# Stick-breaking attention in groups of two head pairs

### What does this kernel compute?

```python
def block(args):
    q_blk, start = args
    ...
    z = jnp.einsum('bhqd,bhkd->bhqk', q_blk, kh).astype(jnp.float32) * scale
    mask = k_pos[None, :] < q_pos[:, None]
    log_keep = jnp.where(mask, jax.nn.log_sigmoid(-z), 0.0)
    between = lax.cumsum(log_keep, axis=3, reverse=True) - log_keep
    a = jnp.where(mask, jnp.exp(jax.nn.log_sigmoid(z) + between), 0.0)
    return jnp.einsum('bhqk,bhkd->bhqd', a.astype(vh.dtype), vh)
...
proj = h @ w_in
q, k, v, gate_b, gate_c, conv_h, pool_in = jnp.split(proj, SPLIT_POINTS, axis=-1)
...
return jnp.concatenate([attn, conv, pool], axis=-1) @ w_out
```

### What was edited?

The logits of pairs 0 and 1 become one group on TensorE, those of pairs 2 and 3 another, and in the same way the outputs. Within a group the wider matmuls come first, then the narrower ones. ScalarE takes Abs of both pairs, Exp of both, then Ln of both. The order of all three queues follows. The buffer of the exponentials moves to `xn`, which is free at that time; the separate buffer of the masked logs is dropped, and the remaining ones are doubled. The last lines of each function that only rename buffers are left out.

```diff
@@ buffers
-        z_abs = as_.take(2, CAUSAL)
-        z_ln = as_.take(2, CAUSAL)
-        z_lk = as_.take(2, CAUSAL)
-        z_a = as_.take(2, CAUSAL)
+        z_abs = as_.take(4, CAUSAL)
+        z_ln = as_.take(4, CAUSAL)
+        z_a = xn[:, :, :].rearrange("p t d -> p (t d)")[:, 0:4 * CAUSAL].rearrange("p (a b) -> p a b", a=4)
@@ TensorE
-                    def pair_logits(s):
...
+                    def logits(pairs):
+
+                        wait(pe, s_min, c0 + pairs[0])
+                        for s in pairs:
+                            for g in range(2):
+                                o = 64 * g
+                                mm(mid[2 * (s % 2) + g][:, 0:S], s_k[o:o + 64, s, 0:P], s_q[o:o + 64, s, :], start=True, stop=True)
+                        for s in pairs:
+                            for g in range(2):
+                                o = 64 * g
+                                last = mm(mid[2 * (s % 2) + g][:, S:CAUSAL], s_k[o:o + 64, s, P:S], s_q[o:o + 64, s, P:S],
+                                          start=False, stop=True, skip_group_check=True)
+                            last.then_inc(s_z, 1)
...
-                    def pair_out(s):
...
+                    def outs_of(pairs):
+
+                        pe.wait_ge(s_exp, c0 + pairs[-1] + 1)
+                        wait(pe, s_lo, c0 + pairs[0])
+                        for s in pairs:
+                            for g in range(2):
+                                h, a = 2 * s + g, 2 * (s % 2) + g
+                                mm((bank6, bank7)[s % 2][64 * g:64 * g + 64, 0:S], s_v[:, 0, h * AD:(h + 1) * AD], z_a[:, a, 0:S], start=True, stop=False)
...
                     half_slot(4, 0, bank)
                     pe.wait_ge(evac, evacs[0] - 1)
-                    pair_logits(0)
+                    logits((0, 1))
                     half_slot(4, 1, bank)
                     gemm_cols(b + 5, next_bank())
+                    gemm_cols(b + 6, next_bank())
                     pair_sums(0)
-                    pair_logits(1)
-                    gemm_cols(b + 6, next_bank())
-                    pair_out(0)
+                    pair_sums(1)
                     bank = next_bank()
                     half_slot(7, 0, bank)
-                    pair_sums(1)
                     pe.wait_ge(evac, evacs[0] - 1)
-                    pair_logits(2)
+                    logits((2, 3))
                     half_slot(7, 1, bank)
-                    pair_out(1)
+                    outs_of((0, 1))
                     gemm_cols(b + 8, next_bank())
+                    bank = next_bank()
+                    half_slot(9, 0, bank)
                     pair_sums(2)
-                    pair_logits(3)
-                    gemm_cols(b + 9, next_bank())
-                    pair_out(2)
+                    half_slot(9, 1, bank)
+                    pe.wait_ge(s_min, c0 + 3)
                     pe.wait_ge(s_lo, c0 + 2)
...
                 if kind == "stick":
-                    pair_out(3)
+                    outs_of((2, 3))
@@ ScalarE
+                        def exps(pairs):
+
+                            for s in pairs:
+                                sc.wait_ge(s_min, c0 + s + 1)
+                                wait(sc, s_out, c0 + s - 1)
+                                act_fn(z_a[:, 2 * (s % 2):2 * (s % 2) + 2, :], z_abs[:, 2 * (s % 2):2 * (s % 2) + 2, :], ACT.Exp).then_inc(s_exp, 1)
...
+                        def logs(pairs):
+
+                            done = 3 * (c0 + pairs[0])
+                            sides = [slice(2 * (s % 2), 2 * (s % 2) + 2) for s in pairs]
+                            for i, s in enumerate(pairs):
+                                sc.wait_ge(s_z, c0 + s + 1)
+                                if s >= 2:
+                                    sc.wait_ge(s_exp, c0 + s - 1)
+                                act_fn(z_abs[:, sides[i], :], down[s % 2][:, :].rearrange("p (a b) -> p a b", a=2)[:, :, 0:CAUSAL],
+                                       ACT.Abs).then_inc(s_abs, 1)
+                            for i in range(2):
+                                sc.wait_ge(s_abs, done + 1 + i)
+                                act_fn(z_abs[:, sides[i], :], z_abs[:, sides[i], :], ACT.Exp, scale=-1.0).then_inc(s_abs, 1)
+                            for i, s in enumerate(pairs):
+                                sc.wait_ge(s_abs, done + 3 + i)
+                                wait(sc, s_cs, c0 + s - 1)
+                                act_fn(z_ln[:, sides[i], :], z_abs[:, sides[i], :], ACT.Ln, bias=1.0).then_inc(s_abs, 1)
+
-                        pair_log(0)
                         high(b + 7)
-                        high(b + 8)
-                        pair_exp(0)
-                        pair_log(1)
+                        logs((0, 1))
+                        for j in (8, 9, 10):
+                            high(b + j)
+                        exps((0, 1))
+                        logs((2, 3))
                         pair_high(0)
-                        high(b + 9)
-                        pair_exp(1)
-                        pair_log(2)
-                        high(b + 10)
                         pair_high(1)
                         high(b + 11)
-                        pair_exp(2)
-                        pair_log(3)
-                        pair_high(2)
                         high(b + 12)
-                        pair_exp(3)
+                        exps((2, 3))
...
+                        pair_high(2)
                         pair_high(3)
@@ VectorE
+                        low(b + 7)
+                        slot_out(4)
+                        slot_out(5)
                         pair_keep(0)
-                        slot_out(4)
-                        low(b + 7)
-                        slot_out(5)
+                        pair_keep(1)
+                        low(b + 8)
+                        slot_out(6)
                         pair_min(0)
-                        low(b + 8)
-                        pair_keep(1)
-                        slot_out(6)
-                        pair_low(0)
                         pair_min(1)
                         low(b + 9)
-                        pair_keep(2)
                         slot_out(7)
                         low(b + 10)
+                        pair_keep(2)
+                        slot_out(8)
+                        pair_low(0)
                         pair_low(1)
-                        slot_out(8)
+                        pair_keep(3)
                         pair_min(2)
                         low(b + 11)
-                        pair_keep(3)
                         slot_out(9)
-                        pair_low(2)
```

More of the change, by code:

```diff
@@ L947, in pair_sums @@
                         for g in range(2):
-                            lk, z = z_lk[:, g, :], mid[2 * (s % 2) + g]
+                            lk, z = z_ln[:, 2 * (s % 2) + g, :], mid[2 * (s % 2) + g]
                             mm(z[:, 0:S], tri, lk[:, 0:S], start=False, stop=True, skip_group_check=True)
@@ L952, in pair_sums @@
                         last.then_inc(s_cs, 1)
-                    def pair_out(s):
[L955 to L963, removed]
+                    def outs_of(pairs):
[6 more added lines that the diff above has]
+                        for s in pairs:
+                            for g in range(2):
+                                h, a = 2 * s + g, 2 * (s % 2) + g
+                                last = mm((bank6, bank7)[s % 2][64 * g:64 * g + 64, P:S], s_v[:, 1, h * AD:(h + 1) * AD], z_a[:, a, S:CAUSAL],
+                                          start=False, stop=True)
+                            last.then_inc(s_out, 1)
                     first_slots(u + 1, b, [next_bank() for t in range(T)])
@@ L1450, in pair_high @@
                             act_fn(m_hi[:, s, :], (bank6, bank7)[s % 2][:, 0:S], ACT.Copy).then_inc(s_hi, 1)
[L1452 to L1463, removed]
@@ L1960, in pair_min @@
                             for g in range(2):
-                                last = v.scalar_tensor_tensor(z_abs[:, g, :], cs[:, g, 0:CAUSAL], 0.0, cst("addmask"), ALU.min, ALU.add)
+                                last = v.scalar_tensor_tensor(z_abs[:, 2 * (s % 2) + g, :], cs[:, g, 0:CAUSAL], 0.0, cst("addmask"), ALU.min, ALU.add)
                             last.then_inc(s_min, 1)
@@ L1968, in pair_keep @@
                         def pair_keep(s):
-                            ve.wait_ge(s_abs, 3 * (c0 + s) + 3)
+                            ve.wait_ge(s_abs, 3 * (c0 + s - s % 2) + 5 + s % 2)
                             z = down[s % 2][:, :].rearrange("p (a b) -> p a b", a=2)
+                            ln = z_ln[:, 2 * (s % 2):2 * (s % 2) + 2, :]
                             for g in range(2):
-                                last = v.scalar_tensor_tensor(z_ln[:, g, :], z[:, g, 0:CAUSAL], 0.0, z_ln[:, g, :], ALU.max, ALU.add)
```

(25 more changed lines are left out.)

### What did one profiled run look like?

How to read it: one execution, slowest core, us unless ns; L and a number is a source line. 1 busy time by engine, 2 the same in 40 slices (tenths; PEclk the granted TensorE clock), 3 DMA queues, 4 the chain that set the end, 5 groups by cost and what they waited for, 6 DMA issues and landing times.

```text
span 1911.0 us, 27806 instructions
## 1 busy us (share of the span) xinstructions
PE 1899.2 (99%) x10665; PEld 1650.8 (86%) x10665; DVE 1284.9 (67%) x1327; ACT 1030.1 (54%) x1193; POOL 188.5 (10%) x162
## 2 busy tenths in 40 slices
PE   9999999999999999999999999999999999999998
PEld 8888899888888888888888889888888888988887
DVE  5866766766666677766676666676667666666665
ACT  5544564544554557644454446664455445665453
POOL 2800222100010000100010002210001000301000
PEclk9999999999999999999999999999999999999999
DMA  8655554555665543555566565465656556545652
GB/s 300 227 187 183 192 159 151 198 182 191 198 201 195 188 146 124 197 198 186 187 205 197 192 193 183 134 206 189 197 176 207 189 183 193 199 133 190 195 186 100
DMA packets 262277, 355.27 MB, mean 186 GB/s; under 512 B 9025, under 2 KB 230721, under 8 KB 262210
## 3 DMA queue, kind: packets, MB, share of 16 engines
q1 hardware_dynamic: 258754, 341.76, 54.8%
q0 software_dynamic: 3456, 12.58, 1.8%
HBM read 353.27 MB, written 1.05 MB: 185 GB/s over the span
## 4 chain that ended last, share of the span: by engine, by line
PE 87%; DVE 1%; ACT 1%; issue 1%; POOL 0%; DVEq 0%; POOLq 0%; ACTq 0%
PE down L597 27%; PE gate_banks L472 13%; PE up_banks L472 12%; PE gate_banks L477 7%; PE up_banks L477 6%; PE up_banks L539 4%; PE up_banks L456 3%; PE up_banks L457 3%; PE up_banks L458 3%; PE up_banks L545 2%; PE gate_banks L637 1%; PE gate_banks L667 0%; PE up_banks L487 0%; PE up_banks L489 0%; PE up_banks L488 0%
## 5 line engine op out<-in xcount | busy, mean ns | idle before, releaser
L1507 DVE TENSOR_TENSOR w_lo<-raw,w_hi 128x2048 fp32r<-128x2048 f32 x309 | 706.0, 2287 | 286.1 <-ACT w_hi L1083 286.0
L1083 ACT ACTIVATE w_hi<-raw 128x2048 fp32r<-128x2048 f32 (+1 forms) x321 | 610.5, 1902 | 211.2 <-PE down L597 177.1
L472 PE MATMUL gate_banks<-h_both,w_hi 128*128 128x512 f32 x1280 | 305.8, 391 | 0.0
L472 PEld LDWEIGHTS gate_banks<-h_both,w_hi 128*128 128x128 f32 x1280 | 235.6, 188 | 46.0
L472 PE MATMUL up_banks<-h_both,w_hi 128*128 128x512 f32 x1152 | 273.9, 390 | 0.0
L597 PE MATMUL down<-w_hi,m_hi 128*128 128x512 f32 x832 | 269.1, 394 | 1.4 <-DVE m_lo L1738 0.9
L597 PE MATMUL down<-w_lo,m_hi 128*128 128x512 f32 x832 | 265.4, 390 | 0.0
L597 PE MATMUL down<-w_hi,m_lo 128*128 128x512 f32 x832 | 265.1, 390 | 0.0
L472 PEld LDWEIGHTS up_banks<-h_both,w_hi 128*128 128x128 f32 x1152 | 215.6, 188 | 44.7
L597 PEld LDWEIGHTS down<-w_hi,m_lo 128*128 128x128 f32 x832 | 156.2, 188 | 33.3
L597 PEld LDWEIGHTS down<-w_lo,m_hi 128*128 128x128 f32 x832 | 156.3, 188 | 33.0
(11 more groups left out here) (250 smaller groups left out, 2134.8 us busy)
## 6 DMA issues: line engine op xcount, KB each, us to landing
raw<-in_ffn_w_gu SPq DMA_DIRECT2D x88, 1024.0 KB, 5.1
raw<-in_ffn_w_down SPq DMA_DIRECT2D x88, 1024.0 KB, 4.9
raw<-in_ffn_w_gate SPq DMA_DIRECT2D x44, 1024.0 KB, 5.3
raw<-in_ffn_w_up SPq DMA_DIRECT2D x44, 1024.0 KB, 5.3
raw<-in_w_in SPq DMA_DIRECT2D x20, 1024.0 KB, 5.5
raw<-in_ret_w_in SPq DMA_DIRECT2D x13, 1024.0 KB, 5.4
raw<-in_w_o SPq DMA_DIRECT2D x8, 1024.0 KB, 5.0
raw<-in_w_out SPq DMA_DIRECT2D x8, 1024.0 KB, 4.9
```

Source lines behind the costliest of these rows:

```text
L472: mm(banks[:, j * 2 * S:(j + 1) * 2 * S], w_hi[:, r, c:c + P], h_both[:, k, :, :].rearrange("p a b -> p (a b)"), start=(k == 0), stop=(k = ...
L1083: act_fn(w_hi[:, r, 0:width], raw[:, r, 0:width], ACT.Copy).then_inc(hi_ready, 1)
L1507: v.tensor_tensor(w_lo[:, r, 0:width], raw[:, r, 0:width], w_hi[:, r, 0:width].bitcast(f32), ALU.subtract).then_inc(lo_ready, 1)
```

### How fast was the old version?

| | |
|---|---|
| median of three runs | 1914.67 us |
| time of the profiled execution | 1912.87 us |
| its span | 1911.0 us |
| TensorE matmul busy | 1899.2 us (99%) |
| VectorE busy | 1284.9 us (67%) |
| ScalarE busy | 1030.1 us (54%) |
| mean granted TensorE clock | 1.00 |
| longest waits of TensorE after its start | 1.7, 0.9, 0.6, 0.5 us |

### Did it help?

New time over old: 1.0067, so slower.

The changed kernel takes 1926.07 us (median of six runs, 1925.01 to 1928.34) against 1913.17 us for the kernel before in the same comparison: a ratio of 1.0067, 95% interval [1.0056, 1.0077]. It is slower by 12.9 us.

A forecast was written before the change was run, and what follows sets the result against it. TensorE, busy 99% of the span, was taken to bound the kernel. 1914.7 + 10 (waits) - 3 (grouping) + 2 (clock) = 1923.7 us; predicted 1923.5 us, range 1918.5 to 1930.

The forecast's parts named there:

- TensorE bounds the stage, so what counts is what its queue gains or loses: Two stick-breaking sublayers: TensorE busy 99% of the span; fewer ScalarE table loads and freed VectorE time bring nothing.
- TensorE waits for a copy, a table load and two exponentials: Outputs of pairs 0 and 1: TensorE stands for tile 10's copy (1.91 us), load (1.28), exponentials (2 x 0.85); twice, +10 us.
- The lower clock behind the gaps: After the two new TensorE gaps of 5 us, the granted clock may fall for a short time: +2 us, an estimate.
- The grouping gains 3 us: Each sublayer loses four boundaries between pairs' groups and projection, and heads may overlap better: 0.2 to 0.6 us per group, eight groups.
- The later groups have slack: Groups after the outputs of pairs 0 and 1 in each sublayer: no added TensorE wait was counted for them.
- the starting value of 1914.7 us: The time from which the forecast's sum starts, before the lost and gained terms are added.

### Why was the prediction right, and which terms were off?

The kernel became slower by 12.9 us (1913.2 to 1926.1) because ScalarE's queue holds the rounded copy of weight tile 10 ahead of the exponentials of head pairs 0 and 1. That copy may start only when TensorE has finished tile 7, and the outputs of these pairs come on TensorE right behind tile 7. With the exponentials put ahead of that copy and nothing else changed, the kernel took 1912.0 us; with the ungrouped kernel's own exponential put behind that copy, it took 1925.9 us.

The steps of the prediction, one by one:

- *TensorE bounds the stage, so what counts is what its queue gains or loses.* Right. Its busy time moved by 1 us, ScalarE's fell by 12 us, and the time rose, with 11.8 us of new waits in TensorE's queue (9.9 and 1.9).
- *TensorE waits for a copy, a table load and two exponentials, 4.9 to 5.1 us in each of two sublayers: +10 us.* Right in mechanism and size: 4.95 us each, 9.9 us. It could be read from the kernel before, since the copy of tile 11 was seen waiting for TensorE there, and since the load and the exponential had durations.
- *The lower clock behind the gaps: +2 us.* The mechanism was right, the size was half of what it cost. The granted clock fell to 0.50 in the gap and stayed there for some 4 us of work behind it, in both sublayers, 1.9 us lost each time. With the gap filled by other matmuls the clock stayed at 1.00 and the kernel took 3.8 us less. The estimate had only one stretch at the end of the span to go by, where the mean was 0.94.
- *The grouping gains 3 us.* Right in size: with the two waits taken away by queue order alone the grouped kernel took 1910.2 us, 2.9 us less than the kernel before (interval 0.8 to 4.4). Two pairs' logits take 1.51 us in one group and took 0.86 us each in two, outputs 1.45 against 0.81 each; over both sublayers that is about 1.5 us. The rest lies at the edges between groups and in the sums, and no run took it apart. On the boundary the Trainium skill, "TensorEngine Tiling (Array Packing)", section "Key Properties", says that a change of the tiling mode drains TensorE. The trace agrees on the way in: 64-row logits start 0.21 us behind the last full-width matmul, and the sums, which keep the full width, 0.12. On the way out it does not tell: the first projection matmul takes 0.22 us to the next start behind the logits, but 0.20 behind the sums too, where the shape does not change, and a regular one 0.12.
- *The later groups have slack.* This holds for the later groups, but the logits of pairs 2 and 3, ahead of them, were left out of the sum. They now need the minima of both earlier pairs, and waited 0.94 us in each sublayer, 1.9 us in all. VectorE made the remainder of tile 8 first, which took 3.36 us there, with GpSimd operations overlapping it, instead of 2.29. With the minima ahead of the remainder the wait was gone and the kernel took 1.8 us less. Whether the order alone would have made the wait is open: the extra 1.07 us of the remainder is more than the 0.94 us of the wait.

The sum by the measured terms is 9.9 + 3.8 + 1.8 - 2.9 = 12.6 us, against 12.9 measured. The last two terms together are, by the way they were measured, the distance from the kernel with the exponentials put ahead (1912.0 us) to the kernel before. So the test of the sum is its first two terms: 13.7 us, against the 14.1 us that this one move took away. The forecast was a rise of about 9 us: the clock's term was mis-sized by 2 us, and a wait of 2 us was missed. That the time itself came out nearer, 1923.5 us forecast against 1926.1, is luck: the starting value of 1914.7 us lay 1.5 us above the 1913.2 measured with the change.

### What carries over to other kernels?

When steps of a pipeline are put into groups, write down for every queue what each entry waits for, and look for an entry that waits for another engine's work while something behind it in the queue is what that engine needs next; here the whole chain behind such an entry (copy, table load, two exponentials) became TensorE's wait, although ScalarE was busy for 53% of the span. Price a gap on TensorE with what follows it at the lower clock too: here 4.95 us of waiting cost about 6.9. A grouping that saves boundaries can be kept when the waits it makes are ordered away: here two moved lines turned 12.9 us lost into 2.9 us gained (interval 0.8 to 4.4).

### What did the runs show of the hardware?

VectorE and GpSimd held each other up. In the changed kernel the remainder of tile 8 on VectorE (both inputs in SBUF) took 3.36 us instead of 2.29, and the GpSimd operation that ran into it took 3.23 us; the second sublayer shows the same (3.35 and 3.23 us), and the same GpSimd operation took 1.27 us in the kernel before. The rows, rough as GpSimd's are, fit a turn-taking: GpSimd's earlier operation ended at 1200.95, the remainder ended 2.16 us later at 1203.11, and GpSimd's next one ended 1.15 us behind that.

```profile
1199.49 1.46 POOL L2141 TENSOR_TENSOR big<-big,const 128x512 f32<-128x512 f32 x1
1201.03 3.23 POOL L2142 TENSOR_TENSOR big<-big 128x512 f32<-128x512 f32 x1
```

The Trainium skill, "SBUF — State Buffer", section "Who interferes with whom", says that a VectorE instruction with two SBUF inputs contends with a GpSimd instruction that reads SBUF. The trace agrees. With the remainder moved behind the minima it no longer overlapped with GpSimd; the operation took 1.29 us on GpSimd and two remainders 4.48 us on VectorE. Whether the order without the contention would have made the wait of 0.94 us was not tried; by these rows, as an estimate, a remainder of 2.29 us would have let the minima end 1.07 us earlier, and the wait would have been gone without any change of order.

The granted clock fell in gaps of 4.95 and 4.21 us, and in none of the waits of 0.25 to 0.94 us in these stretches, where it stayed at 1.00.
